# Attention units of a deep block on one core: narrow query tiles joined, gate products ahead of both turnings, next layer's halves at the end

### What is the reference?

```python
proj = h @ w_in[l]
(qa, ka, va, qb, kc, vc, ksl, vsl, kw, vw, g_nsa, g_a, g_b) = jnp.split(proj, IN_OFFSETS, axis=-1)
y_a = swa_sink_attention(...)      # window of 128, one sink logit per head
k_cmp, v_cmp = compress(...), compress(...)
nsa_gates = jax.nn.sigmoid(g_nsa)
y_b = nsa_attention(...)           # gb0 * o_c + gb1 * o_s + gb2 * o_w
merged = jax.nn.sigmoid(g_a) * (y_a @ w_up_a[l]) + jax.nn.sigmoid(g_b) * (y_b @ w_up_b[l])
x = x + merged @ w_out[l]
```

### What was edited?

A unit may now hold several query tiles: tiles 0 and 1 of a branch are one unit, side by side in the same score banks and the same probability buffer, tiles 2 and 3 are units of their own. That makes 40 units in 20 pairs. In each pair the gate block now comes before both turnings, which follow each other directly; some blocks hold all 24 matmuls of a gate tile. The last two pairs have no gate block; three half-products `up(0, 0)`, `up(1, 0)` and `up(2, 0)` stand among their turnings and values, the first one in bank 7. Splits of attention outputs into high and low parts on ScalarE and VectorE move accordingly.

```diff
+SHARES = [(0, 1), (2,), (3,)]
+UNITS = [(r, kind, qs) for r in range(4)
+         for kind, qs in [("A", qs) for qs in SHARES] + [("C", (0,))]
+         + [(k, qs) for qs in (SHARES if r < 3 else SHARES[::-1]) for k in "SW"]]
 NU = len(UNITS)
...
-BLOCK = 12
-LAST_A, LAST_B = NT - 1, PER - 1
+LAST_A, LAST_B = len(SHARES) - 1, PER - 1
 SEAMS = [n for n in range(2, NU, 2) if n % PER in (0, LAST_A + 1)]
...
+def gate_block(pair):
+
+    turn, at = divmod(pair, PER // 2)
+    if turn == 3:
+        return ALONE + 9 + at, 0, 24
+    return (ALONE + 3 * turn + (0, 0, 1, 1, 2)[at], *((0, 12), (12, 24), (0, 12), (12, 24), (0, 24))[at])
+
+
+GATED = NU // 2 - 2
+ENDS = {2 * p + 3: gate_block(p)[0] for p in range(GATED) if gate_block(p)[2] == 24}
...
+def pieces(n):
+
+    r, kind, qs = UNITS[n]
+    at, out = 0, []
+    for s, qt in enumerate(qs):
+        k0, k1 = span(kind, qt)
+        out.append((s, qt, k0, k1, at, at + s * (kind == "A")))
+        at += k1 - k0
+    return out
...
+        FIRST_UP = 7
...
             def scores(n):
...
-                    k0, k1 = span(kind, qt)
-                    for e in range(2):
+                    for (_, qt, k0, k1, o, _), e in product(pieces(n), range(2)):
                         rows = slice(64 * e, 64 * e + 64)
-                        mm = nc.tensor.matmul(psum[b + e][:, 0:k1 - k0], qk[rows, r + 4 * (kind != "A"), qt * P:(qt + 1) * P],
+                        mm = nc.tensor.matmul(psum[b + e][:, o:o + k1 - k0], qk[rows, r + 4 * (kind != "A"), qt * P:(qt + 1) * P],
                                               qk[rows, 8 + "ASW".index(kind), k0:k1], start=True, stop=True)
...
             def turn_probs(n):
...
-                    k0, k1 = span(kind, qt)
-                    for e in range(2):
+                    for e, (_, _, k0, k1, o, c) in product(range(2), pieces(n)):
                         for i in range((k1 - k0) // P):
-                            mm = nc.tensor.transpose(psum[4 + e][:, i * P:(i + 1) * P], prob(n)[:, e, i * P:(i + 1) * P], ident)
+                            mm = nc.tensor.transpose(psum[4 + e][:, o + i * P:o + (i + 1) * P],
+                                                     prob(n)[:, e, c + i * P:c + (i + 1) * P], ident)
                 mm.then_inc(tr_done, 1)
...
             scores(0)
             scores(1)
             gate(EARLY, 8, 24)
-            for n in range(0, NU, 2):
+            for n in range(0, 2 * GATED, 2):
                 for m in (n + 2, n + 3):
-                    if m < NU:
-                        scores(m)
-                turn_probs(n)
+                    scores(m)
                 if n in SEAMS:
                     values(n - 1)
-                if n < NU - 4:
-                    gate(ALONE + n // 4, BLOCK * (n // 2 % 2), BLOCK * (n // 2 % 2 + 1))
-                elif n == NU - 2:
-                    pe.wait_ge(scored, NU)
-                    up(0, 0)
+                gate(*gate_block(n // 2))
+                turn_probs(n)
                 turn_probs(n + 1)
                 if n and n not in SEAMS:
                     values(n - 1)
                 values(n)
+            scores(NU - 2)
+            scores(NU - 1)
+            turn_probs(NU - 4)
+            values(NU - 5)
+            turn_probs(NU - 3)
+            pe.wait_ge(ga_out, GATES - EARLY)
+            up(0, 0, FIRST_UP)
+            values(NU - 4)
+            pe.wait_ge(scored, NU)
+            up(1, 0)
+            turn_probs(NU - 2)
+            values(NU - 3)
+            turn_probs(NU - 1)
+            up(2, 0, T0["up"] % 4)
+            values(NU - 2)
             values(NU - 1)
-            for u, half in ((1, 0), (0, 1), (1, 1)):
-                up(u, half)
-            for u in range(2, 8):
+            for u in range(3):
+                up(u, 1)
+            for u in range(3, 8):
                 for half in range(2):
                     up(u, half)
...
             def exponent(n):
...
-                    k0, k1 = span(kind, qt)
-                    w = k1 - k0 + (kind == "A")
-                    for e in range(2):
-                        last = nc.scalar.activation(prob(n)[:, e, 0:w], prob(n)[:, e, 0:w], ACT.Exp, scale=-1.0,
-                                                    bias=stat[:, n % 3, 1, e:e + 1], accum_out=stat[:, n % 3, 2, e:e + 1])
+                    for (s, _, k0, k1, _, c), e in product(pieces(n), range(2)):
+                        p, at = prob(n)[:, e, c:c + k1 - k0 + (kind == "A")], 2 * s + e
+                        last = nc.scalar.activation(p, p, ACT.Exp, scale=-1.0, bias=stat[:, n % 3, 1, at:at + 1],
+                                                    accum_out=stat[:, n % 3, 2, at:at + 1])
                 last.then_inc(pexp_done, 1)
...
                 if n == 1:
                     split_hi(C0["w_in"] + w_chunk(GATE0 + EARLY) + RING)
-                j = ALONE + (n - 5) // 4
-                if n % 4 == 1 and ALONE <= j < GATES:
-                    split_hi(C0["w_in"] + w_chunk(GATE0 + j) + RING)
-                if n >= NU - 3:
-                    for k in ((0, 1), (2, 3), (4,), (5,), (6,))[n - (NU - 3)]:
+                if n == NU - 3:
+                    done(C0["w_in"] + w_chunk(GATE0 + GATES - 1))
+                    for k in range(4):
                         head_split(k)
+                if n in ENDS:
+                    split_hi(C0["w_in"] + w_chunk(GATE0 + ENDS[n]) + RING)
+                if n >= NU - 1:
+                    head_split(n - (NU - 1) + 4)
...
-                    for e in range(2):
-                        if e and kind == "A":
+                    for (s, _, k0, k1, o, c), e in product(pieces(n), range(2)):
+                        w, at = k1 - k0, 2 * s + e
+                        bias = abias[r % 2][:, e, TA - w:TA] if kind == "A" else tbias[r % 2][:, e, S - w:S]
+                        if at == 1 and kind == "A":
                             step.wait(step.v)
-                        ins = nc.vector.tensor_tensor_reduce(p[:, e, 0:w], psum[b + e][:, 0:w], bias[:, e, :], -1.0 / BIAS_UNIT,
+                        ins = nc.vector.tensor_tensor_reduce(p[:, e, c:c + w], psum[b + e][:, o:o + w], bias, -1.0 / BIAS_UNIT,
                                                              sinkb[:, r + 4 * e:r + 4 * e + 1] if kind == "A" else FAR,
-                                                             ALU.add, ALU.min, stat[:, n % 3, 1, e:e + 1])
+                                                             ALU.add, ALU.min, stat[:, n % 3, 1, at:at + 1])
                 ins.then_inc(scored, 1)
...
-                step(nc.vector.reciprocal(st[:, 3, 0:2], st[:, 2, 0:2]))
-                w = span(kind, qt)[1] - span(kind, qt)[0]
-                for e in range(2):
-                    p, inverse = prob(n)[:, e, 0:w], st[:, 3, e:e + 1]
+                step(nc.vector.reciprocal(st[:, 3, 0:2 * len(qs)], st[:, 2, 0:2 * len(qs)]))
+                for (s, qt, k0, k1, _, c), e in product(pieces(n), range(2)):
+                    p, inverse = prob(n)[:, e, c:c + k1 - k0], st[:, 3, 2 * s + e:2 * s + e + 1]
...
                     gate_copy(EARLY)
-                j = ALONE + (n - 5) // 4
-                if n % 4 == 1 and ALONE <= j < GATES:
-                    gate_copy(j)
-                if NU - 2 <= n < NU:
-                    low_head(n - (NU - 2))
-            for k in range(2, 7):
-                low_head(k)
+                if n in ENDS:
+                    gate_copy(ENDS[n])
+                if n == NU - 2:
+                    for k in range(4):
+                        low_head(k)
+                if n >= NU - 1:
+                    low_head(n - (NU - 1) + 4)
+            low_head(6)
```

More of the change, by code:

```diff
@@ L13 @@
 from contextlib import ExitStack
+from itertools import product
 import numpy as np
@@ L105 @@
 GATE0 = 17
-UNITS = [(r, kind, q) for r in range(4)
-         for kind, q in [("A", q) for q in range(NT)] + [("C", 0)] + [(k, q if r < 3 else NT - 1 - q) for q in range(NT) for k in "SW"]]
+SHARES = [(0, 1), (2,), (3,)]
+UNITS = [(r, kind, qs) for r in range(4)
+         for kind, qs in [("A", qs) for qs in SHARES] + [("C", (0,))]
+         + [(k, qs) for qs in (SHARES if r < 3 else SHARES[::-1]) for k in "SW"]]
 NU = len(UNITS)
@@ L112, with width @@
 ALONE = EARLY + 1
-BLOCK = 12
-LAST_A, LAST_B = NT - 1, PER - 1
+LAST_A, LAST_B = len(SHARES) - 1, PER - 1
 SEAMS = [n for n in range(2, NU, 2) if n % PER in (0, LAST_A + 1)]
+def gate_block(pair):
[5 more added lines that the diff above has]
+ENDS = {2 * p + 3: gate_block(p)[0] for p in range(GATED) if gate_block(p)[2] == 24}
 def span(kind, qt):
     return (max(0, (qt - 1) * P) if kind == "A" else 0), (qt + 1) * P
+def pieces(n):
[6 more added lines that the diff above has]
+    return out
+def width(n):
+    return sum(k1 - k0 for _, _, k0, k1, _, _ in pieces(n))
 def program(nc, io):
@@ L1047, in scores @@
             def scores(n):
-                r, kind, qt = UNITS[n]
+                r, kind, _ = UNITS[n]
```

(35 more changed lines are left out.)

### Where does the old version spend its time?

How to read it: one execution, slowest core, us unless ns; L and a number is a source line. 1 busy time by engine, 2 the same in 40 slices (tenths; PEclk the granted TensorE clock), 3 DMA queues, 4 the chain that set the end, 5 groups by cost and what they waited for, 6 DMA issues and landing times.

```text
span 2135.8 us, 28457 instructions
## 1 busy us (share of the span) xinstructions
PE 2104.0 (99%) x10280; PEld 1724.0 (81%) x10280; DVE 1154.7 (54%) x1804; ACT 973.9 (46%) x1337; POOL 973.3 (46%) x421
## 2 busy tenths in 40 slices
PE   9999999999999999999999999999999999999998
PEld 6788888888888888878888888888777788888886
DVE  7876666312477788877422221420677655666422
ACT  6325634334444555544544343453556553444432
POOL 4444544456543433335544456565221244444563
PEclk9999999999999999999999999999999999999999
DMA  8763566833333433413233223344321132333232
GB/s 349 263 220 127 198 231 248 221 94 97 103 126 115 146 114 106 146 58 111 89 98 98 86 79 99 100 146 146 104 63 41 54 105 88 93 102 94 81 99 73
DMA packets 74480, 267.48 MB, mean 125 GB/s; under 512 B 8648, under 2 KB 11592, under 8 KB 67994
## 3 DMA queue, kind: packets, MB, share of 16 engines
q1 hardware_dynamic: 71018, 260.43, 38.4%
q10 hardware_dynamic: 3376, 5.90, 0.9%
HBM read 262.95 MB, written 8.07 MB: 127 GB/s over the span
## 4 chain that ended last, share of the span: by engine, by line
PE 77%; issue 13%; POOL 5%; DVE 3%; DMA 1%; ACT 0%; SPq 0%; POOLq 0%; DVEq 0%; ACTq 0%
PE bank L588 64%; POOL wlo L537 5%; PE bank L1042 3%; PE bank L1114 2%; PE bank L611 1%; PE bank L1099 1%; PE bank L1063 1%; PE bank L1082 1%; DMA ada_first<-ada_d 1%; PE bank L615 1%; DVE x L1748 1%; DVE ada_first L1775 1%; PE bank L983 1%; PE bank L732 1%; DVE sq L1744 0%
## 5 line engine op out<-in xcount | busy, mean ns | idle before, releaser
L537 POOL TENSOR_TENSOR wlo<-raw,whi 128x1024 fp32r<-128x1024 f32 x382 | 928.1, 2438 | 1093.9 <-ACT whi L1184 1093.8
L1184 ACT ACTIVATE whi<-raw 128x1024 fp32r<-128x1024 f32 x382 | 400.8, 1055 | 551.4 <-PE bank L588 541.8
L588 PE MATMUL bank<-h_hi,whi 128*128 128x512 f32 x1632 | 639.3, 392 | 0.1
L588 PE MATMUL bank<-h_lo,whi 128*128 128x512 f32 x1632 | 635.3, 389 | 0.0
L588 PE MATMUL bank<-h_hi,wlo 128*128 128x512 f32 x1632 | 635.2, 389 | 0.0
L588 PEld LDWEIGHTS bank<-h_hi,whi 128*128 128x128 f32 x1632 | 306.3, 188 | 67.3 <-issue 3.4
L588 PEld LDWEIGHTS bank<-h_hi,wlo 128*128 128x128 f32 x1632 | 306.3, 188 | 63.8
L588 PEld LDWEIGHTS bank<-h_lo,whi 128*128 128x128 f32 x1632 | 306.4, 188 | 62.7
L588 PE MATMUL bank<-g_hi,whi 128*128 128x512 f32 x592 | 230.3, 389 | 0.0
L588 PE MATMUL bank<-g_lo,whi 128*128 128x512 f32 x592 | 230.3, 389 | 0.0
L588 PE MATMUL bank<-g_hi,wlo 128*128 128x512 f32 x592 | 230.3, 389 | 0.0
(11 more groups left out here) (366 smaller groups left out, 2800.6 us busy)
## 6 DMA issues: line engine op xcount, KB each, us to landing
raw<-f_in_d SPq DMA_DIRECT2D x88, 512.0 KB, 3.6
raw<-m_d SPq DMA_DIRECT2D x65, 512.0 KB, 3.7
ada_f<-ada_d SPq DMA_DIRECT2D x24, 1024.0 KB, 6.8
raw<-g_in_d SPq DMA_DIRECT2D x44, 512.0 KB, 3.6
raw<-w_in_d SPq DMA_DIRECT2D x41, 512.0 KB, 3.7
ada_a<-ada_d SPq DMA_DIRECT2D x16, 1024.0 KB, 5.0
csb<-cs_d SPq DMA_DIRECT2D x32, 448.0 KB, 6.2
raw<-a_in_d SPq DMA_DIRECT2D x24, 512.0 KB, 5.9
```

The costliest lines, as they stand in the source:

```text
L537: nc.gpsimd.tensor_tensor(wlo[:, s], raw[:, s], whi[:, s].bitcast(F32), ALU.subtract).then_inc(lo_ready, 1)
L588: mm = nc.tensor.matmul(psum[bank][:], w[:, s, kk, :], xs[part == "lo"][:, k, :], start=first and kk == 0 and i == 0, stop=last and kk == ...
L1184: nc.scalar.activation(whi[:, s], raw[:, s], ACT.Copy).then_inc(hi_ready, 1)
```

### How long did it take before?

| | |
|---|---|
| time, median of 3 runs | 2139.72 us (2137.75 to 2141.38) |
| profiled execution, its own time | 2137.88 us |
| its span in the profile | 2135.8 us |
| PE busy | 2104.0 us (99%) |
| PEld busy | 1724.0 us (81%) |
| DVE, ACT, POOL busy | 1154.7, 973.9, 973.3 us (54%, 46%, 46%) |
| granted TensorE clock, mean | 0.996 of full |
| the gate products beside attention (L1042), first to last start | 1502.0 to 1662.9 us |
| the `up` products (L1114), first to last start | 1672.6 to 1718.9 us |

### What happened to the run time?

New time over old: 1.0102, so slower.

The kernel became slower: 2159.53 us (median of 5 runs, 2158.05 to 2159.76) against 2137.98 us before in the same comparison, a ratio of 1.0102 with a 95% interval of 1.0091 to 1.0113. That is +21.6 us, above the range given. The profiled execution took 2159.76 us with a span of 2157.9 us, 22.1 us more than the span before. The gate products beside the attention start at 1502.0 us before and 1502.2 us after; the last `up` product starts at 1740.9 us after and at 1718.9 us before, so this stretch grew by 21.8 of the 22.1 us.

A forecast was written before the change was run, and what follows sets the result against it. TensorE was taken to bound the stretch; savings of about -8 us and +17 us of exposed copies gave +9, taken as +8: 2148 us, between 2138 and 2157, with chance 0.72 of slower.

The forecast's parts named there:

- the bare copy: Between both turnings of 18 pairs: TensorE idles near 0.95 us for ScalarE's copy out of banks 4 and 5, +17 us.
- The saving of 1.4 us: Between the two turnings: the gate block no longer parts them, an estimated 0.07 us in each of 20 pairs.
- Fewer pairs: In the attention: six of 26 pairs go, each carrying an estimated 0.5 us of changes between kinds of work, 3 us.
- The step that failed: At the attention's end: up halves fill the 2.93 us wait for VectorE and perhaps 1 us around it.
- waits of the compressed units: In the compressed units: their waits may go too, so the sum of +9 us was taken as +8.
- The way to the other side: In the pairs: exposed copy costs only 0.4 us each (7 us), fewer units return 12 us, about 2135 us; faster: chance 0.12.
- risk of a lower clock from many short gaps: On TensorE: a lower granted clock after many short gaps, a smaller risk above the forecast; no size or chance given.
- The other rival: In the order-undone follow-up's forecast: first turning waits for wide units' probabilities; under half comes back, 2149 us or more; no chance given.

### Why the direction was right and the size wrong

**Main cause, foreseen, and sized too small.** In each pair of units the two turnings (the transpositions of the probabilities into PSUM banks 4 and 5) write the same banks, so the second waits for ScalarE's copy of the first. Once the gate block (12 or 24 products that wait for no attention result) stood ahead of both, nothing covered that copy. With the old order put back into the changed kernel it took 2138.8 us instead of 2159.5, and the new order alone, in the kernel as it was, made it 23.2 us slower. So this order is the main cause of the measured loss: 20.7 of 21.6 us, 18.7 if it is taken with the old end. The prediction gave the bare copy 0.95 us in each of 18 pairs, 17 us, and took back an estimated 1.4 us because the gate block no longer parts the turnings: 15.6 us net. The trace has 20.8 us by the starts of the turnings, 1.16 us a pair. The saving of 1.4 us can't be told apart in these runs. For a copy of 768 columns the 1.16 us are 0.31 us from the start of the turning's last product (0.20 of it beyond the 0.109 us that a product takes in a stream), 0.81 us of copy, and 0.14 us from its end to the next turning. The prediction took 0.1 us each way, and counted the way to the copy from the last product's modelled extent. The Trainium skill, "TensorE: Matmul & The Clock Gate", section "Step-by-step: what each phase is for", says that after the last column enters, the array still needs its drain, which back-to-back products hide and an isolated one cannot. By that rule the hand-over is longer than the spacing of products suggests; the trace agrees, with those 0.31 us from the start of a product of 0.109 us spacing to its reader. How much of them is drain and how much the signal to ScalarE, no run parts.

**Fewer pairs: right in kind, a little too large.** The prediction gave 3 us for six pairs less. With the packing alone, in the old order and with the old end, the kernel took 2135.0 us, 2.3 us below the kernel before (interval of the ratio 0.9979 to 0.9998).

**The step that failed: the end.** The prediction let half-products of the next projection, brought forward, fill a wait of 2.9 us and about 1 us around it, and counted -4 us. With the order of the pairs as before and the new end the kernel took 2138.8 us, with the old end as well 2135.0: +3.8 us. In the changed kernel the old end in place of the new one gave 5.8 us back. So the sign was wrong, and the term was off by 8 to 10 us, more than any other. Two things went otherwise than it said.

First, the wait was not filled. In the changed queue of TensorE only the values of one unit stand between the two turnings; the first half-product stands behind the second turning, which still waited 2.37 us, now for ScalarE's copy. The prediction had held that the last two pairs have other products between their turnings, and charged them nothing. In the kernel before, that turning waited 2.93 us for VectorE, but ScalarE's copy had ended only about 0.6 us earlier (VectorE's work for it ended at 1669.75 us):

```profile
1668.56 0.58 ACT L1589 ACTIVATE tb<-bank 128x512 f32<-128x512 f32 x1
```

With packed units and the old end it waited 2.6 us for the copy. There, by ScalarE's timeline, only the four exponentials of a packed unit (1660.40 to 1662.16 us) stood between the moment the copy could start and its start; in the changed kernel so did the rest of a weight split, behind two head splits more. That is read from the timelines; no run took one of them away.

Second, three halves done early bring forward what follows. The halves of the eight output tiles take their banks from a ring. TensorE reaches the first half of tile 3, which needs a bank that VectorE frees in tile 1, 8.2 us behind the last values, while ScalarE, behind a table load of 1.28 us, works on 16 sigmoids for 8.4 us. In the kernel before, two more halves stood in front of that bank. The result is 3.87 us of idle TensorE. With the sigmoids spread between ScalarE's copies that wait was gone and the kernel took 2154.0 us, 5.5 less. The 5.5 us are this wait and, for about 2 us, the lower clock behind it (0.52 from 1710 to 1716 us): the up products filled 47.5 us, 45.5 with the sigmoids spread, and 43.8 where the clock stayed full. The Trainium skill, the same page, section "What's actually happening", says that a monitor sets the share of clock pulses that pass by how busy TensorE has been; the trace agrees in that each low stretch among the up products follows a wait of TensorE, but not every such wait is followed by one.

**The sum, by what was measured.** Packing -2.3 us, new end +3.8 us, new order +20.7 us: +22.2 us, against +21.6 us measured. These are successive steps from the kernel before to the changed one, so they add up by construction; the 0.6 us is between two sets of runs of the kernel before. The split of the last two depends on the sequence: with the old end the new order cost 18.7 us (2153.7 against 2135.0), and the new end then cost 5.8. The prediction had -3, -4 and +15.6 in their places; the further 1 us or so that it took off for waits of the compressed units can't be told apart in any run. The way to the other side that it named, a bare copy of only 0.4 us a pair, fell to the 1.16 us. Its risk of a lower clock from many short gaps did not come true: among the 18 pairs it stayed at 1.00. The other rival, that the wide units' longer chains through VectorE and ScalarE would bring back what the old order saves, fell: with the old order three waits of 0.7 us for VectorE are all that it showed among the pairs with gate products.

### What carries over to other kernels?

A block of independent products that stands between two steps on the same PSUM bank is not only filler: it hides the reader's copy. Before moving it, name for each wait what covers it now and what will cover it then, and charge the full distance from the last product's start to the reader, the copy and the way back, here 1.2 us for 0.8 us of copy. Work fills a wait only if it stands ahead of the waiting instruction in its engine's queue. When work is pulled ahead, follow the queue to the next resource that it needs, here a bank that hangs on another engine's queue, since it will be asked for sooner by as much.

### What did the runs show of the hardware?

Eighteen waits of 0.8 to 1.2 us, 7 to 13 us from one to the next, left the granted clock at 1.00. Waits of 2.4 to 3.9 us were followed by a lower one in some places and not in others. The same wait of 2.37 us was followed by 1.00 in the changed kernel and by 0.72 with only the later sigmoids moved; a wait of 2.63 us by 0.68 with packed units alone and by 1.00 with the new order added; a wait of 2.93 us by 0.72 in the kernel before and by 1.00 with only its order changed. The wait of 3.87 us was followed by 0.52 in the changed kernel and by 0.72 with the old order put back. The 192 up products filled 43.8 us where the clock stayed full and up to 47.5 us where it did not. What decides between these cases the runs do not show.

In the kernel before, the wait of 2.93 us at the end had its cause on VectorE, by its timeline:

```profile
1662.02 0.74 DVE L2198 TENSOR_SCALAR ta<-ta,stat,gates 128x256 f32<-128x256 f32 x2
...
1666.85 2.90 DVE L2198 TENSOR_SCALAR sq<-sq,stat,gates 128x256 f32<-128x256 f32 x2
1666.93 2.35 POOL L537 TENSOR_TENSOR wlo<-raw,whi 128x1024 fp32r<-128x1024 f32 x1 [12.22 <-ACT whi L1184]
```

Two such instructions took 0.74 us alone and 2.90 us while GpSimd's split ran beside them. In the changed kernel the addition of two tiles took 0.69 us alone and 1.98 us beside a split that ran from 1710.58 to 1712.94 us:

```profile
1703.18 0.69 DVE L2276 TENSOR_TENSOR ta<-ta,tb 128x512 f32<-128x512 f32 x1
...
1711.52 1.98 DVE L2276 TENSOR_TENSOR ta<-ta,tb 128x512 f32<-128x512 f32 x1
```

That the split is what slowed them was not tested apart. The Trainium skill, "SBUF — State Buffer", section "SBUF: two separate sides", says that GpSimd and some kinds of VectorE instruction share one pair of ports as an exclusive lock held for a whole instruction; the trace agrees, since the excess of 2.16 us is near the 2.35 us of the one GpSimd instruction, and the slowed addition ends behind the split.
